# Prompt attention: every second bisection count taken by summed signs on ScalarE, the candidate flipped through a pointer scalar, the index weighting on GpSimd

### Which function is being tuned?

```python
def indexer_scores(qi, wi, ki):
    dots = jnp.einsum('bqhd,bkd->bqhk', qi, ki, preferred_element_type=jnp.float32) * IDX_DIM ** -0.5
    return jnp.einsum('bqhk,bqh->bqk', jax.nn.relu(dots), wi.astype(jnp.float32) * IDX_HEADS ** -0.5)

def select_topk(scores, admissible, k):
    vals, idx = lax.top_k(jnp.where(admissible, scores, -jnp.inf), k)
    return idx, jnp.isfinite(vals)
```

### What was edited?

The steps 1, 3, 5, ... of the bisection (16 of the 32) are counted on ScalarE: one Sign activation of candidate minus score, summed along the row; VectorE judges that sum and flips the candidate at the start of the next head's turn. The candidate is flipped with `tensor_scalar` and a pointer scalar where it was `scalar_tensor_tensor` or `tensor_tensor` before. The scaling by the weight moves from ScalarE to GpSimd, ahead of its sum. Scores are lifted by 2**48. `choose` has 15 instructions where it had 8: 6 of them over the row's whole width where there were 7, and 9 over one column where there was 1. Cut to its core:

```diff
+def judge_signs(v, step, width, signs, miss):
+    return v.tensor_scalar(miss, signs, float(width - 2 * TOPK), float(1 << (BITS - 1 - step)), ALU.is_gt, ALU.mult)
+
+def flip(v, step, miss, cand):
+    if step == 0:
+        return v.tensor_scalar(cand, miss, 1 << (BITS - 2), None, ALU.bitwise_xor)
+    if step == BITS - 1:
+        return v.tensor_scalar(cand, cand, miss, None, ALU.bitwise_xor)
+    return v.tensor_scalar(cand, cand, miss, 1 << (BITS - 2 - step), ALU.bitwise_xor, ALU.bitwise_xor)
...
+def choose(v, x, ties, cand, cnt, own, low):
+    found, above, equal, step_up, left = (own[:, k:k + 1] for k in range(5))
+    pattern, size = cand.bitcast(F32), step_up
+    yield v.tensor_scalar(size.bitcast(I32), cand, 0x7fffffff, None, ALU.bitwise_and)
+    yield v.tensor_scalar(above, size, NORMAL, None, ALU.is_ge)
+    yield v.tensor_scalar(found, pattern, above, None, ALU.mult)
+    yield v.tensor_scalar(ties, x, found, 0.0, ALU.is_gt, ALU.add, accum_out=cnt)
+    yield v.tensor_scalar(step_up, size, LEAST_LIFTED, UP, ALU.max, ALU.mult)
+    yield v.tensor_scalar(above, cnt, float(TOPK), step_up, ALU.is_ge, ALU.mult)
+    yield v.tensor_scalar(found, found, above, None, ALU.add)
+    yield v.tensor_scalar(ties, x, found, 0.0, ALU.is_equal, ALU.add, accum_out=equal)
+    yield v.tensor_scalar(above, cnt, float(TOPK), equal, ALU.is_ge, ALU.mult)
+    yield v.tensor_scalar(left, cnt, -1.0, float(TOPK), ALU.mult, ALU.add)
+    yield v.tensor_scalar(left, left, above, None, ALU.add)
     yield v.tensor_tensor_scan(ties, ties, ties, 0.0, ALU.add, ALU.max)
-    yield v.tensor_scalar(ties, ties, cnt, None, ALU.is_gt)
-    yield v.scalar_tensor_tensor(out=ties, in0=x, scalar=least, in1=ties, op0=ALU.is_le, op1=ALU.mult)
-    yield v.scalar_tensor_tensor(out=x, in0=x, scalar=least, in1=ties, op0=ALU.is_lt, op1=ALU.max)
+    yield v.tensor_scalar(ties, ties, left, step_up, ALU.is_gt, ALU.mult)
+    yield v.scalar_tensor_tensor(out=x, in0=ties, scalar=found, in1=x, op0=ALU.add, op1=ALU.is_gt)
     yield v.tensor_scalar(x, x, low, None, ALU.mult)
...
@@ attend, gpsimd: sum_scores
                     for c, w in spans(width(u)):
                         k += 1
+                        wait(pool, relu_done, k)
+                        of = relu[:, (k - 1) % 2, 0:w]
+                        pool.tensor_scalar(of, of, wi[u % 2][:, h:h + 1], 1.0, ALU.mult, ALU.mult).then_inc(weighted, 1)
                         wait(pool, weighted, k)
...
@@ attend, scalar
-                    act.activation(relu[:, b, 0:w], S[s][:, 0:w], ACT.Relu, scale=HD ** -0.5 * HEADS ** -0.5).then_inc(relu_done, 1)
+                    act.activation(relu[:, b, 0:w], S[s][:, 0:w], ACT.Relu, scale=HD ** -0.5 * HEADS ** -0.5 * LIFT).then_inc(relu_done, 1)
                     n["relu"].add()
-                    wait(act, relu_done, n["relu"].at())
-                    act.activation(relu[:, b, 0:w], relu[:, b, 0:w], ACT.Copy, scale=wi[t % 2][:, h:h + 1]).then_inc(weighted, 1)
...
+            def count_signs(t, step):
+                W = width(t)
+                wait(act, topk_step, candidate_set(t, step))
+                wait(act, signs_done, signs_counted(t, step) - 1)
+                act.activation(signs[:, 0:W], scores[t % 3][:, 0:W], ACT.Sign, bias=cand[:].bitcast(F32), scale=-1.0,
+                               accum_out=lean[:]).then_inc(signs_done, 1)
...
                             copies(share(t, h, 4), t, n)
+                        if steps_beside(t, g, h):
+                            u, step = steps_beside(t, g, h)
+                            count_signs(u, step + 1)
                         softmax(width(t), n, h)
...
@@ attend, vector
+            def search(t, step):
                 W = width(t)
-                for step in steps:
-                    if step == 0:
-                        chained(n, v.memset(cand[:], 0))
-                    chained(n, count_at_least(v, ties[:, 0:W], scores[t % 3][:, 0:W], cand[:], count[:]))
-                    chained(n, judge(v, step, count[:], miss[:]))
-                    chained(n, next_candidate(v, step, miss[:], cand[:]))
+                if step == 0:
+                    chained(n, v.memset(cand[:], 0))
+                else:
+                    judge_scalar(t, step - 1)
+                chained(n, count_at_least(v, ties[:, 0:W], scores[t % 3][:, 0:W], cand[:], count[:]))
+                chained(n, judge(v, step, count[:], miss[:]))
+                chained(n, flip(v, step, miss[:], cand[:]))
+
+            def judge_scalar(t, step):
+                wait(v, signs_done, signs_counted(t, step))
+                chained(n, judge_signs(v, step, width(t), lean[:], miss[:]))
+                chained(n, flip(v, step, miss[:], cand[:]))
```

More of the change, by code:

```diff
@@ L10 @@
 I32 = mybir.dt.int32
+I8 = mybir.dt.int8
 ALU = mybir.AluOpType
@@ L154, in project @@
         lf_done = sem("lf_done")
-        lf_sum_done = sem("lf_sum_done")
         c_sum_ps = sem("c_sum_ps")
@@ L525, in next_candidate @@
     return v.scalar_tensor_tensor(out=cand, in0=miss, scalar=1 << (BITS - 2 - step), in1=cand, op0=ALU.bitwise_or, op1=ALU.bitwise_xor)
[L528 to L537, removed]
+CHOOSE_STEPS = 15
+LIFT = float(2.0 ** 48)
+NORMAL = float(2.0 ** -126)
+LEAST_LIFTED = float(2.0 ** -86)
+UP = float(1.25 * 2.0 ** -24)
+def choose(v, x, ties, cand, cnt, own, low):
[12 more added lines that the diff above has]
+    yield v.tensor_scalar(left, left, above, None, ALU.add)
     yield v.tensor_tensor_scan(ties, ties, ties, 0.0, ALU.add, ALU.max)
-    yield v.tensor_scalar(ties, ties, cnt, None, ALU.is_gt)
-    yield v.scalar_tensor_tensor(out=ties, in0=x, scalar=least, in1=ties, op0=ALU.is_le, op1=ALU.mult)
-    yield v.scalar_tensor_tensor(out=x, in0=x, scalar=least, in1=ties, op0=ALU.is_lt, op1=ALU.max)
+    yield v.tensor_scalar(ties, ties, left, step_up, ALU.is_gt, ALU.mult)
+    yield v.scalar_tensor_tensor(out=x, in0=ties, scalar=found, in1=x, op0=ALU.add, op1=ALU.is_gt)
     yield v.tensor_scalar(x, x, low, None, ALU.mult)
@@ L627, in attend @@
         count = sb("count", [P, 1])
+        signs = sb("signs", [P, TOTAL], I8)
+        lean = sb("lean", [P, 1])
+        found = sb("found", [P, 5])
         relu = sb("relu", [P, 2, SPAN + 16])
@@ L654, in attend @@
         topk_step = sem("topk_step")
+        signs_done = sem("signs_done")
         ttr_done = sem("ttr_done")
@@ L686, in has_next_scores, with candidate_set, signs_counted, steps_beside @@
             return FIRST_TOPK <= t + 1 < QT
-        def searched(t):
-            return (3 * BITS + 1 + CHOOSE_STEPS) * max(0, t + 1 - FIRST_TOPK) + (t >= FIRST_TOPK)
+        def candidate_set(t, step):
+            per = 1 + (3 + 2) * BITS // 2 + CHOOSE_STEPS
+            return per * (t - FIRST_TOPK) + (t > FIRST_TOPK) + 1 + 3 * ((step + 1) // 2) + 2 * (step // 2)
+        def signs_counted(t, step):
+            return (BITS // 2) * (t - FIRST_TOPK) + step // 2 + 1
+        def steps_beside(t, g, h):
+            half = BITS // 2
+            if g >= 2:
+                return (t + 1, 2 * (4 * (g - 2) + h)) if has_next_scores(t) else None
+            return (t, half + 2 * (4 * g + h)) if t >= FIRST_TOPK else None
         def index_at(t, j):
@@ L813, in sum_scores @@
                     wait(pool, mask_here[1], 16)
+                if 0 in heads:
+                    wait(pool, wi_here, 16 * u)
                 for h in heads:
@@ L1064, in tile @@
                             copies(share(t, h, 4), t, n)
+                        if steps_beside(t, g, h):
+                            u, step = steps_beside(t, g, h)
+                            count_signs(u, step + 1)
                         softmax(width(t), n, h)
                         if index_at(t, 4 * g + h):
-                            indexer(*index_at(t, 4 * g + h))
+                            u, head = index_at(t, 4 * g + h)
+                            relus(u, head, width(u), n)
             for t in range(QT):
@@ L1117, in chained @@
                 wait(v, topk_step, n["topk"].at())
-            def search(t, steps):
+            def search(t, step):
                 W = width(t)
-                for step in steps:
-                    if step == 0:
-                        chained(n, v.memset(cand[:], 0))
-                    chained(n, count_at_least(v, ties[:, 0:W], scores[t % 3][:, 0:W], cand[:], count[:]))
-                    chained(n, judge(v, step, count[:], miss[:]))
-                    chained(n, next_candidate(v, step, miss[:], cand[:]))
[L1129 to L1136, removed]
+                if step == 0:
[9 more added lines that the diff above has]
+                chained(n, flip(v, step, miss[:], cand[:]))
             def tile(t):
@@ L1145, in tile @@
                         bias = scores[t % 3]
-                        for ins in choose(v, bias[:, 0:W], ties[:, 0:W], cand[:], count[:], NEG):
+                        judge_scalar(t, BITS - 1)
```

(5 more changed lines are left out.)

### What did one profiled run look like?

The page is one execution under the profiler, slowest core; times in us unless marked ns, Lnnn a source line. Parts: engine busy times, 40 slices in busy tenths (PEclk is TensorE's granted clock), DMA queues, the critical chain, the costliest instruction groups (busy, mean ns, idle before and its releaser), DMA issues. The chain is left out here.

```text
span 4692.6 us, 63624 instructions
## 1 busy us (share of the span) xinstructions
PE 4054.2 (86%) x24094; PEld 3251.2 (69%) x24094; DVE 2695.3 (57%) x4939; ACT 1872.1 (40%) x2789; POOL 949.0 (20%) x895
## 2 busy tenths in 40 slices
PE   7999367778887878978787898979999999999997
PEld 5878245455555555545456544869999999999997
DVE  4333189898899999897245433643344353443533
ACT  3333245565556665644422233113233243332331
POOL 0222333232223222300567620000000000000000
PEclk9999668899899999989898887989999999999998
DMA  3333310000000000000567841344544544444442
GB/s 138 117 123 107 116 38 24 28 21 17 17 17 17 12 17 17 5 8 5 213 197 215 272 144 68 126 140 112 142 110 122 140 122 124 126 125 134 122 130 64
DMA packets 460584, 444.93 MB, mean 95 GB/s; under 512 B 26584, under 2 KB 405155, under 8 KB 460340
## 3 DMA queue, kind: packets, MB, share of 16 engines
q1 hardware_dynamic: 403252, 256.73, 19.3%
q0 software_dynamic: 57104, 185.15, 11.9%
HBM read 371.71 MB, written 69.95 MB: 94 GB/s over the span
## 5 line engine op out<-in xcount | busy, mean ns | idle before, releaser
L507 DVE TENSOR_SCALAR_CACHE_REDUCE at_ties<-at_scores,at_cand 128x272 f32<-128x272 f32 (+14 forms) x480 | 685.1, 1427 | 9.1
L1550 PE MATMUL ff_ps<-ff_h_high,ff_w_high 128*128 128x412 f32 x1760 | 619.6, 352 | 25.1 <-DVE ff_w_low L1644 25.1
L1551 PE MATMUL ff_ps<-ff_h_low,ff_w_high 128*128 128x412 f32 x1760 | 615.9, 350 | 0.0
L1552 PE MATMUL ff_ps<-ff_h_high,ff_w_low 128*128 128x412 f32 x1760 | 613.5, 349 | 0.0
L1644 DVE TENSOR_TENSOR ff_w_low<-ff_w_raw,ff_w_high 128x2048 fp32r<-128x2048 f32 (+1 forms) x150 | 375.6, 2504 | 189.2 <-ACT ff_w_high L1599 189.1
L1599 ACT ACTIVATE ff_w_high<-ff_w_raw 128x2048 fp32r<-128x2048 f32 (+1 forms) x150 | 311.5, 2077 | 360.1 <-PE ff_ps L1552 357.9
L1011 ACT ACTIVATE at_probs<-at_probs,at_nmax 128x144 f32<-128x144 f32 (+15 forms) x256 | 310.3, 1212 | 333.3 <-DVE at_nmax L1091 332.5
L820 POOL TENSOR_TENSOR at_scores<-at_relu,at_scores 128x688 f32<-128x688 f32 (+18 forms) x175 | 293.5, 1677 | 723.5 <-ACT at_relu L1050 712.0
L1024 ACT ACTIVATE at_pT_sb<-tr 128x512 f32<-128x512 f32 x544 | 304.8, 594 | 338.0 <-PE tr L900 337.3
L880 PE MATMUL S<-at_kbT,at_queries_b 73*128 73x512 f32 (+16 forms) x768 | 306.7, 529 | 108.5 <-DMA at_kbT<-dram_KTD 37.7
L1550 PEld LDWEIGHTS ff_ps<-ff_h_high,ff_w_high 128*128 128x128 f32 x1760 | 331.4, 188 | 27.9 <-issue 26.0
(11 more groups left out here) (327 smaller groups left out, 7815.3 us busy)
## 6 DMA issues: line engine op xcount, KB each, us to landing
ff_w_raw<-in_w_gate SPq DMA_DIRECT2D x110, 512.0 KB, 4.0
ff_w_raw<-in_w_up SPq DMA_DIRECT2D x110, 512.0 KB, 5.3
ff_w_raw<-in_w_down SPq DMA_DIRECT2D x80, 704.0 KB, 6.1
out_PN<-pn POOLq DMA_DIRECT2D x17, 1000.0 KB, 6.2
at_q_raw<-dram_QTA SPq DMA_DIRECT2D x124, 128.0 KB, 2.8
x_in<-in_x_rows SPq DMA_DIRECT2D x17, 512.0 KB, 3.9
dram_HN<-x_in POOLq DMA_DIRECT2D x17, 512.0 KB, 7.7
dram_QTA<-qaiT POOLq DMA_DIRECT2D x17, 512.0 KB, 5.4
```

The costliest lines, as they stand in the source:

```text
L507: return v.tensor_scalar(out, x, cand.bitcast(F32), 0.0, ALU.is_ge, ALU.add, accum_out=cnt)
L1550: pe.matmul(out, w_high[p][:, w], high, start=first, stop=False)
L1551: pe.matmul(out, w_high[p][:, w], low, start=False, stop=False)
L1552: return pe.matmul(out, w_low[p][:, w], high, start=False, stop=last)
```

### How long did it take before?

| what | us |
|---|---|
| median of the timed runs | 4690.65 |
| span of the profiled execution | 4692.6 |
| PE busy over the span | 4054.2 (86%) |
| DVE busy | 2695.3 (57%) |
| ACT busy | 1872.1 (40%) |
| POOL busy | 949.0 (20%) |

### Did it help?

Slower: a run takes 2.2% more time than it did.

The changed kernel takes 4797.49 us (median), where the kernel before took 4690.7 us. The ratio is 1.0222, with a 95% interval of 1.0207 to 1.0237: slower by 2.2%. The forecast was 4500 us, faster by 4%. One of the four executions took 5008.99 us in the chip's slower state, at a granted clock of 0.79 where the other three had 0.905 to 0.907, and is left out of the ratio.

The account below looks back on a forecast made before the run. VectorE was taken to bound attend, busy 1472 of 1700 us; 420 us leave it, but TensorE's 1345 us and some 130 us idle stay, so the gain was put at 190: 4690 less 190 is 4500 us, range 4425 to 4590.

Parts of the forecast that it names:

- a gain of 190 us: Whole kernel: 4690 less 190 is 4500 us; faster by over 0.2% given 0.93.
- The work removed from VectorE: VectorE, 600 to 2300 us: 240 of 480 counts, 342 us, plus 79 us of flips; 420 us less on the path.
- 79 us: VectorE's candidate flips: some 0.175 us saved on each of 450, at 0.154 us where the old form took 0.329.
- The work added to ScalarE: ScalarE: 240 sign counts at about 1.2 us plus reading the sum, some 330 us; loses 175 us of scaling.
- The feared way to a slower kernel: ScalarE: Sign in another table than Exp, 480 loads, 620 us, about 4900 us; slower by over 0.2% given 0.05.
- TensorE is next: Stage after the change: not all 420 us comes out, as TensorE's 1345 us of work stay, granted clock near 0.9.
- ScalarE's wait for each candidate: ScalarE must wait, in order, for each candidate ahead of its exponential and copies; no size given.
- 130 us of idle time in choose: TensorE during choose: VectorE gives no logits, so some 130 us of idle time, an estimate, stay.
- nine tenths of the rest: TensorE expected busy about nine tenths of the stage outside choose.

### Why was the prediction wrong?

The forecast was a gain of 190 us, to 4500 us; the kernel became 107 us slower.

**The main cause.** VectorE lost 397 us of work in the whole kernel and gained a wait of 418.8 us for ScalarE's sign counts. The change put each sign count behind the head's copies in ScalarE's list. Those copies wait for TensorE to turn probabilities. In TensorE's list the turning stands behind the head's logits, and these wait for one of the two buffers S in PSUM, which VectorE's reading or ScalarE's relu must first release. So a sign count whose candidate had long been ready ran only after that whole chain; VectorE, which must judge it before its next count and its next logits, waited, and released the buffers later in turn. With the sign count alone moved ahead of the copies the kernel took 4544.5 us where the changed one took 4797.5 us, and VectorE's wait fell from 418.8 to 8.6 us at the same work on ScalarE.

**The work removed from VectorE: right in kind, a little too large.** The forecast took 420 us off VectorE; its busy time fell by 397 us. Of the 480 counts, 685.1 us, 240 stayed with 343.1 us, so 342 us went, as forecast. For the flips, which form the next candidate, the forecast took 0.154 us each, the time of a one-column tensor_scalar with constants, and so 79 us. The form with a pointer scalar takes 0.214 us, so 450 of them save 147.9 - 96.4 = 51.5 us. These are the rows of VectorE after (L507 the counts, L528 the flips, L519 the judgement of the sign sums):

```profile
L507 DVE TENSOR_SCALAR_CACHE_REDUCE at_ties<-at_scores,at_cand 128x272 f32<-128x272 f32 (+14 forms) x240 | 343.1, 1429 | 8.4
...
L528 DVE TENSOR_SCALAR at_cand<-at_cand,at_miss 128x1 int32<-128x1 int32 x450 | 96.4, 214 | 16.0
...
L519 DVE TENSOR_SCALAR at_miss<-at_lean 128x1 int32<-128x1 f32 x240 | 36.9, 154 | 419.9 <-ACT at_signs L1099 418.8
```

**The work added to ScalarE: about right.** 330 us were forecast for the sign counts with the reading of their sums; the two groups took 302.7 and 45.7 us, 348 us:

```profile
L1099 ACT ACTIVATE at_signs<-at_scores,at_cand 128x272 int8<-128x272 f32 (+14 forms) x240 | 302.7, 1261 | 162.2 <-DVE at_cand L525 142.9 <-DVE at_cand L528 19.0
...
L1099 ACT ACTIVATION_READ_ACCUMULATOR at_signs<-at_scores,at_cand 128x1 f32 x240 | 45.7, 190 | 0.0
```

One sign count over 1808 columns took 1.78 to 1.80 us. The Trainium skill (ScalarE: Activation LUTs, section "What ACT_TABLE_LOAD costs") gives 280 ns plus 0.833 ns a column for an activation with a pointer bias; an estimate by that page is 1.79 us, and the trace agrees. With the scaling gone to GpSimd, ScalarE's busy time in the whole kernel rose by 121 us, where the forecast's 330 less 175 is 155 us.

**The feared way to a slower kernel did not happen.** The forecast's way to a loss was that Sign would need another activation table than Exp, at two table loads of 1.3 us for each sign count, some 620 us. In the trace a table load does take 1.28 us, but in attend ScalarE ran only one, ahead of its first exponential: 240 Sign activations stand behind it among Exp, Copy and Relu, and one costs 1.26 us on average where an exponential costs 1.21. The kernel became slower for a reason to which the forecast gave no time.

**The step that failed: a wait that the forecast put at nothing.** The forecast said "TensorE is next" and took the stage's new length from that next-busiest engine. It named ScalarE's wait for each candidate, "ahead of its exponential and copies", though in the changed list the count stands behind the copies; that wait was 162.2 us, of which 142.9 us before the first sign count of each of the 15 searches. It left out the wait the other way, VectorE's for the sum, and did not ask what stands ahead of the sign count in ScalarE's list. That wait was 418.8 us, as much as the 420 us that the forecast took off VectorE's path. After the change TensorE was busy for 1382 of 1762 us, 78%, and VectorE and ScalarE 61% each: a ring of waits set the time, and no single engine.

Three more numbers bear on the ring. With the sign counts cut to 16 columns at the same place, which leaves the search without its true counts, the time fell by 199 us. With the weighting put back on ScalarE it rose by 66 us. And the loss grows with the length of the rows: up to the tile of 784 keys the changed kernel was 25.6 us ahead, but it lost 129.7 us after that. Why the balance tips just there is not settled. From 1040 keys on the indexer's scores come in two parts, which take both buffers S, and ScalarE's relus behind its exponential must free them; the first of these are made two tiles ahead, in the second half of the tile of 784 keys. That fits, but no run took it apart.

**The sum behind the 190 us does not follow from its terms.** The forecast kept TensorE's 1345 us of work, added 130 us of idle time in choose, and had TensorE busy nine tenths of the rest: 1345 / 0.9 + 130 is 1624 us, only 76 us below the 1700 us it started from. A gain of 190 us would have needed 97%. The share itself was no bad guess. Let choose be the stretch from a tile's last logits before it to its first behind it. Outside these stretches TensorE was busy 86% before the change, 85% after it, and 90% with the sign count moved ahead of the copies; inside them it stood idle for 136, 157 and 103 us.

**The clock followed the waits, and made the stage longer in turn.** TensorE ran the same 24094 matmuls in each kernel, yet was busy for 4054.2 us before, 4105.2 us after, and 3995.3 us with the sign count moved; before and behind attend its busy time is the same within 3 us before and after the change. In attend, after the change, it was busy for 1382 of 1762 us at a granted clock of 0.85. The same stretch (start:end, us; PE, PEld, DVE, ACT, POOL busy us, PEclk, DMA share, GB/s) of the kernel before, and with the sign count moved:

```profile
600.00:2261.00 1661.00, 1327.64 (x7844) 873.31 (x7840) 1453.62 (x2973) 948.93 (x1541) 429.39 (x247) 0.89 0.05 17
...
600.00:2111.00 1511.00, 1272.08 (x7844) 846.54 (x7840) 1059.49 (x2623) 1070.25 (x1824) 589.78 (x438) 0.92 0.06 19
```

So of the 101.7 us by which attend grew, 55 us are matmuls that ran at a lower clock, and 47 us are idle time. Of the 251 us that moving the sign count took off, 110 us are the clock and 141 us idle time. This splits TensorE's own time; how much of the matmuls' slowing lay on the chain that set the time is open. The changed kernel and the one with the sign count moved have the same list for TensorE, so the lower clock came with the waits that the sign count's place made, and is no second, independent cause.

**What the idea was worth.** With the sign counts ahead of the copies the kernel gains 148 us on the kernel before (4693.0 to 4544.5 us); the flip, choose and the weighting on GpSimd, with all counts on VectorE (4634.2 us), gain 59 us of these. The 4544.5 us lie inside the forecast's range of 4425 to 4590 us, but in part by luck: TensorE's matmuls took 59 us less in all at a higher clock, where the forecast had TensorE's work stay at 1345 us.

### What carries over to other kernels?

When work moves from a full engine to one with room, busy time says only whether it fits. Read the other engine's list: what stands ahead of the new instruction, what that waits for, and whether it waits, in a ring, for the engine that was to be relieved. Put the moved work where the engine is idle and its input is already there; here one block moved by one place was worth 253 us, while taking nearly all of the moved work away at the bad place was worth 199 us.

### What did the runs show of the hardware?

A one-column instruction can cost as much as a wide one. The old flip of the candidate, scalar_tensor_tensor with two inputs in SBUF, took 159 ns in the median but 329 ns on average and 3.61 us at worst. The trace of the kernel before shows what it waited for. VectorE:

```profile
583.72 3.61 DVE L525 SCALAR_TENSOR_TENSOR at_cand<-at_miss,at_cand 128x1 int32<-128x1 int32 x1
```

GpSimd at that time:

```profile
583.63 3.69 POOL L830 TENSOR_TENSOR at_ki_low<-at_ki_low,at_ki_high 128x1664 fp32r<-128x1664 f32 x1
```

The flip began 0.09 us after GpSimd's instruction and ended within 0.01 us of its end (587.33 and 587.32). It is no single case: each of the 75 old flips that took over 0.2 us overlaps an instruction of GpSimd in the trace. The new flip, with one tensor input and the other value through a pointer scalar, took 211 to 218 ns in all its 450 executions, though GpSimd was busier (1110.7 us against 949.0) and over a hundred of them began and ended within one of its instructions. It is the slower form when nothing is in the way (214 against 159 ns), and the faster one on average (214 against 329 ns). The Trainium skill (SBUF — State Buffer, section "Who interferes with whom") says that a VectorE instruction with two SBUF inputs contends with a GpSimd instruction that reads SBUF, and one with at most one such input, outside the two-port modes, does not; the trace agrees with both.
